# The 32 sample rows in four column groups of TensorE instead of a third tile

### What is the reference?

```
h = x @ w_in                       # 1024 -> 6 x 512: q_a, k_a, v_a, q_b, k_b, v_b
o_a = dilated window attention(q_a, k_a, v_a)     # the sample tokens also read caches
o_b = stick-breaking attention(q_b, k_b, v_b)
out = concat(RMSNorm(o_a), RMSNorm(o_b)) @ w_o    # 1024 -> 1024
x = LayerNorm(alpha * x + out)
x = LayerNorm(alpha * x + FFN(x))  # layer 0: dense SwiGLU, 1024 -> 2816 -> 1024
                                   # layer 1: two of eight experts of 3584
```

### What was edited?

The third tile's passes are taken out of the key and value projections, w_o and down. In the projections one new unit, ahead of the last value chunk, computes the 32 sample rows of all four key and value chunks into the four 32-partition quarters of one bank, one chunk to a quarter; the slots of these chunks are held until then, and VectorE copies the quarters out one by one. In w_o and down, the four quarters of bank 6 are two output halves times two halves of the contraction, and VectorE adds both partial sums to the residual, in two additions for each half instead of one. In down, the four groups are issued at every second contraction step.

```diff
@@ -154,8 +154,26 @@
 DOWN_WHOLE = len(DENSE_CHUNKS) - 2
 MOE_CHUNKS = FFE // CH
 MOE_F = FFE // P
-UNITS_Q, UNITS_KV = FPC, T
-PROJ_UNITS = 2 * UNITS_Q + 4 * UNITS_KV
+
+KV_CHUNKS = (1, 2, 4, 5)
+PROJ_STEPS = [(c, n) for c in range(5) for n in range(T - 1 if c in KV_CHUNKS else FPC)]
+PROJ_STEPS += [("sample", None)] + [(5, n) for n in range(T - 1)]
+PROJ_UNITS = len(PROJ_STEPS)
+SAMPLE_UNIT = PROJ_STEPS.index(("sample", None))
+PROJ_COPIES = PROJ_UNITS + len(KV_CHUNKS) - 1
+WO_UNITS = 2 * (T - 1) + 1
+
+
+def last_use(c):
+
+    return max([x + 1 for x, step in enumerate(PROJ_STEPS) if step[0] == c] + [SAMPLE_UNIT + 1] * (c in KV_CHUNKS))
+
+
+def copied_after(unit):
+
+    layer, x = divmod(unit, PROJ_UNITS)
+    return PROJ_COPIES * layer + x + 1 + (len(KV_CHUNKS) - 1) * (x >= SAMPLE_UNIT)
+
 
 
 KEY_UNITS = [("far", None)] + [x for s in range(GSEQ) for x in (("near", s), ("half", s, 0), ("half", s, 1))]
@@ -485,15 +503,13 @@
 
         for L in range(LAYERS):
             w_in = ins["w_in"][L].rearrange("(k p) f -> p k f", p=P)
-            at = 0
             for c in range(6):
-                at += UNITS_Q if c % 3 == 0 else UNITS_KV
                 chunk((L, "proj", c), PROJ_SLOTS[L][c], w_in[:, :, c * CH:(c + 1) * CH], KD,
-                      (proj_done, PROJ_UNITS * L + at))
+                      (proj_done, PROJ_UNITS * L + last_use(c)))
             w_o = ins["w_o"][L].rearrange("(k p) f -> p k f", p=P)
             for c in range(2):
                 chunk((L, "wo", c), WO_SLOTS[L][c], w_o[:, :, c * CH:(c + 1) * CH], KD,
-                      (wo_done, 2 * T * L + 2 * (T - 1) + c + 1))
+                      (wo_done, WO_UNITS * (L + 1)))
             if L == 0:
                 n = 0
                 wg, wu = (ins[w][0].rearrange("(k p) f -> p k f", p=P) for w in ("w_gate", "w_up"))
@@ -536,7 +552,11 @@
         def projection_used(L, slot):
 
             c = PROJ_SLOTS[L].index(slot)
-            return proj_done, PROJ_UNITS * L + sum(UNITS_KV if x % 3 else UNITS_Q for x in range(c + 1))
+            return proj_done, PROJ_UNITS * L + last_use(c)
+
+        def quarter(h, part):
+
+            return slice(SAMPLE * (2 * h + part), SAMPLE * (2 * h + part) + SAMPLE)
 
         def page_numbers(eng, where):
             return [eng.value_load(pages[0:1, x:x + 1], min_val=0, max_val=ins["cache_sb_k"].shape[1] - 1) for x in where]
@@ -733,7 +753,7 @@
                                src[b, DEC * WID:PAST * WID].rearrange("(a c) -> a c", a=240)).then_inc(shifted, 16)
 
             for L in range(LAYERS):
-                pool.wait_ge(proj_free, PROJ_UNITS * (L + 1))
+                pool.wait_ge(proj_free, PROJ_COPIES * (L + 1))
                 if L == 0:
                     pool.wait_ge(tables_in, 16 * 11)
 
@@ -799,25 +819,28 @@
             for L in range(LAYERS):
 
                 pe.wait_ge(tp_free, tp_at[L, "k"])
-                unit = PROJ_UNITS * L
-                for c in range(6):
-                    w = arrived(pe, (L, "proj", c))
-                    for n in range(UNITS_Q if c % 3 == 0 else UNITS_KV):
-                        if L == 1 and unit - PROJ_UNITS * L < 6:
-                            pe.wait_ge(ffn_added, 6)
-                        if unit >= 6:
-                            pe.wait_ge(proj_free, unit - 5)
-                        b = bank(2 + unit % 6)
+                for unit, (c, n) in enumerate(PROJ_STEPS, PROJ_UNITS * L):
+                    if L == 1 and unit - PROJ_UNITS * L < 6:
+                        pe.wait_ge(ffn_added, 6)
+                    if unit >= 6:
+                        pe.wait_ge(proj_free, copied_after(unit - 6))
+                    b = bank(2 + unit % 6)
+                    if c == "sample":
+                        w = [arrived(pe, (L, "proj", x)) for x in KV_CHUNKS]
                         for k in range(KD):
-                            if c % 3 == 0:
+                            for q in range(len(KV_CHUNKS)):
+                                last = pe.matmul(b[SAMPLE * q:SAMPLE * q + SAMPLE, :], xTv[:, k, SEQ:TOK], w[q][:, k, :],
+                                                 start=k == 0, stop=k == KD - 1)
+                    else:
+                        w = arrived(pe, (L, "proj", c))
+                        for k in range(KD):
+                            if c in KV_CHUNKS:
+                                last = pe.matmul(b, xTv[:, k, n * P:n * P + P], w[:, k, :], start=k == 0, stop=k == KD - 1)
+                            else:
                                 last = pe.matmul(b[:, 0:TOK], w[:, k, n * P:(n + 1) * P], xTv[:, k, :],
                                                  start=k == 0, stop=k == KD - 1)
-                            else:
-                                last = pe.matmul(b[0:ROWS[n], :], xTv[:, k, n * P:n * P + ROWS[n]], w[:, k, :],
-                                                 start=k == 0, stop=k == KD - 1)
-                        last.then_inc(proj_done, 1)
-                        unit += 1
-                pe.wait_ge(proj_free, PROJ_UNITS * (L + 1))
+                    last.then_inc(proj_done, 1)
+                pe.wait_ge(proj_free, PROJ_COPIES * (L + 1))
 
                 for m in range(2):
                     for t in range(T):
@@ -972,13 +995,19 @@
 
                 pe.wait_ge(tp_free, tp_at[L, "mix"])
                 w_o = [arrived(pe, (L, "wo", c)) for c in range(2)]
-                for t in range(T):
+                for t in range(T - 1):
                     for c, w in enumerate(w_o):
                         b = bank(2 + 2 * t + c)
                         for k in range(KD):
-                            last = pe.matmul(b[0:ROWS[t], :], qT[:, k, t * P:t * P + ROWS[t]], w[:, k, :],
-                                             start=k == 0, stop=k == KD - 1)
+                            last = pe.matmul(b, qT[:, k, t * P:t * P + P], w[:, k, :], start=k == 0, stop=k == KD - 1)
                         last.then_inc(wo_done, 1)
+                for k in range(KD // 2):
+                    for c, w in enumerate(w_o):
+                        for part in range(2):
+                            at = KD // 2 * part + k
+                            last = pe.matmul(bank(6)[quarter(c, part), :], qT[:, at, SEQ:TOK], w[:, at, :],
+                                             start=k == 0, stop=k == KD // 2 - 1)
+                last.then_inc(wo_done, 1)
                 src_tok = x_tok
                 token_to_feature(tp_at[L, "mix"], [lambda t: pe.wait_ge(ln_done, 2 * T * L + t + 1)] * T)
                 pe.wait_ge(tp_free, tp_at[L, "mix"] + 6)
@@ -999,6 +1028,16 @@
                     pe.wait_ge(gu_free, DENSE_F)
 
                     def down(f, w, t):
+                        if t == T - 1 and f % 2 == 0:
+                            return None
+                        if t == T - 1:
+                            for h in range(2):
+                                for part in range(2):
+                                    x = f - 1 + part
+                                    last = pe.matmul(bank(6)[quarter(h, part), :], hT[:, x, SEQ:TOK],
+                                                     w[:, x % FPC, h * CH:(h + 1) * CH],
+                                                     start=f == 1, stop=f == DENSE_F - 1)
+                            return last
                         for h in range(2):
                             last = pe.matmul(bank(2 + 2 * t + h)[0:ROWS[t], :], hT[:, f, t * P:t * P + ROWS[t]],
                                              w[:, f % FPC, h * CH:(h + 1) * CH], start=f == 0, stop=f == DENSE_F - 1)
@@ -1009,6 +1048,7 @@
                         for j in range(m):
                             for t in range(T):
                                 last = down(FPC * c + j, w, t)
+                        assert m % 2 == 0
                         last.then_inc(down_done, 1)
                     rest = [(c, m, arrived(pe, (L, "d", c))) for c, m in DENSE_CHUNKS[DOWN_WHOLE:]]
                     for t in range(T):
@@ -1361,6 +1401,12 @@
         def _(v):
             st = Steps(v, dve_step)
 
+            def add_quarters(h, done):
+
+                x = x_tok[0:SAMPLE, T - 1, h * CH:(h + 1) * CH]
+                st.did(v.scalar_tensor_tensor(x, x, ALPHA, bank(6)[quarter(h, 0), :], ALU.mult, ALU.add))
+                v.tensor_tensor(x, x, bank(6)[quarter(h, 1), :], ALU.add).then_inc(done, 1)
+
             def layer_norm(t, base, gb_in, st):
 
                 r = ROWS[t]
@@ -1378,17 +1424,16 @@
 
             for L in range(LAYERS):
 
-                unit = PROJ_UNITS * L
-                for c in range(6):
-                    for n in range(UNITS_Q if c % 3 == 0 else UNITS_KV):
-                        b = bank(2 + unit % 6)
-                        if c % 3 == 0:
-                            v.wait_ge(proj_done, unit + 1)
-                            v.tensor_copy(qT[:, HP * (c // 3) + n, :], b[:, 0:TOK]).then_inc(proj_free, 1)
```

(36 more changed lines are left out.)

### What did one profiled run look like?

How to read it: one execution, slowest core, us unless ns; L and a number is a source line. 1 busy time by engine, 2 the same in 40 slices (tenths; PEclk the granted TensorE clock), 3 DMA queues, 4 the chain that set the end, 5 groups by cost and what they waited for, 6 DMA issues and landing times.

```text
span 2312.9 us, 23828 instructions
## 1 busy us (share of the span) xinstructions
PE 2054.7 (89%) x9394; PEld 915.3 (40%) x9394; DVE 677.1 (29%) x1051; ACT 304.5 (13%) x661; POOL 135.1 (6%) x248
## 2 busy tenths in 40 slices
PE   8988788999999998877889998999998899988783
PEld 4445333677434445433423333233343233422231
DVE  0144623344103135433512212331212322232114
ACT  0045212100000025412100000000000000000000
POOL 0001520000000000440000000000000000000000
PEclk9999867999999999977789998999999899989997
DMA  9266875699959336787239988385777598999992
GB/s 328 93 187 215 258 238 200 240 376 358 367 202 307 127 125 214 261 254 249 93 147 367 350 331 333 146 303 221 287 293 277 206 348 338 354 339 358 393 394 90
DMA packets 227251, 610.83 MB, mean 264 GB/s; under 512 B 13506, under 2 KB 16578, under 8 KB 224066
## 3 DMA queue, kind: packets, MB, share of 16 engines
q1 hardware_dynamic: 207298, 483.17, 57.6%
q0 software_dynamic: 19840, 126.11, 15.8%
HBM read 603.33 MB, written 72.74 MB: 292 GB/s over the span
## 4 chain that ended last, share of the span: by engine, by line
PE 80%; DVE 7%; ACT 4%; DMA 4%; issue 3%; SPq 2%; DVEq 0%; ACTq 0%
PE psum L1071 24%; PE psum L1082 12%; PE psum L996 8%; PE psum L816 7%; PE psum L1003 5%; PE psum L783 5%; PE psum L979 4%; DMA ring<-in_we_up 3%; PE psum L813 3%; PE psum L880 2%; PE psum L1089 2%; SPq L670 2%; PE psum L936 2%; ACT ring L1166 2%; PE psum L1049 2%
## 5 line engine op out<-in xcount | busy, mean ns | idle before, releaser
L1071 PE MATMUL psum<-ring,kv_or_h 128*64 128x512 f32 (+1 forms) x3072 | 604.7, 553 | 22.5 <-DMA ring<-in_we_up 10.8
L1071 PEld LDWEIGHTS psum<-ring,kv_or_h 128*64 128x64 f32 x3072 | 225.7, 140 | 395.0 <-issue 366.5
L1082 PE MATMUL psum<-ring,kv_or_h 128*64 128x512 f32 x1344 | 309.2, 616 | 15.5 <-ACT kv_or_h L1329 12.1
L1679 DVE TENSOR_SCALAR q_or_o<-q_or_o 128x512 f32<-128x512 f32 (+1 forms) x48 | 18.9, 394 | 606.6 <-ACT q_or_o L1322 606.6
L1082 PEld LDWEIGHTS psum<-ring,kv_or_h 128*64 128x64 f32 x1344 | 97.1, 142 | 205.5 <-issue 185.8
L783 PE MATMUL psum<-ident,ring 128*128 128x128 f32 (+1 forms) x952 | 144.7, 294 | 35.6 <-ACT ring L1166 27.8
L996 PE MATMUL psum<-xT,ring 128*128 128x288 f32 x704 | 173.9, 411 | 0.4 <-ACT xT L1177 0.4
L816 PE MATMUL psum<-ring,xT 128*128 128x512 f32 (+1 forms) x384 | 167.2, 594 | 0.0
L996 PEld LDWEIGHTS psum<-xT,ring 128*128 128x128 f32 x704 | 135.5, 193 | 38.4 <-ACT xT L1177 0.5
L783 PEld LDWEIGHTS psum<-ident,ring 128*128 128x128 f32 (+1 forms) x952 | 106.9, 147 | 110.4 <-issue 43.2
L1166 ACT COPY ring<-psum 128x512 f32<-128x512 f32 (+1 forms) x240 | 127.4, 572 | 120.1 <-PE psum L783 120.1
(11 more groups left out here) (214 smaller groups left out, 1329.3 us busy)
## 6 DMA issues: line engine op xcount, KB each, us to landing
ring<-in_we_gate SPq DMA_DIRECT2D x56, 2048.0 KB, 12.9
ring<-in_we_up SPq DMA_DIRECT2D x56, 2048.0 KB, 16.0
ring<-in_we_down SPq DMA_DIRECT2D x56, 2048.0 KB, 15.6
ring<-in_cache_sb_k SPq DMA_DIRECT2D x128, 256.0 KB, 3.4
ring<-in_cache_sb_v POOLq DMA_DIRECT2D x128, 256.0 KB, 3.6
out<-in_cache_swa_k POOLq DMA_DIRECT2D x16, 2040.0 KB, 11.3
out<-in_cache_swa_v POOLq DMA_DIRECT2D x16, 2040.0 KB, 12.1
ring<-in_w_in SPq DMA_DIRECT2D x12, 2048.0 KB, 18.6
```

The lines of the kernel that those rows point to most:

```text
L1071: last = pe.matmul(b[BT * h:BT * h + BT, 0:width], x[:, k % FPC, k // FPC, :], moving, start=k == 0, stop=k == KD - 1)
L1082: last = pe.matmul(b[BT * h:BT * h + BT, :], hT_of[:, j, half, :], f[:, h * CH:(h + 1) * CH], start=first and half == 0 and j == 0, stop=f ...
```

### How long did it take before?

| | |
|---|---|
| median of 3 runs | 2305.43 us (2305.3 to 2305.72) |
| the profiled execution's own time | 2314.72 us |
| its span | 2312.9 us |
| TensorE matmul busy | 2054.7 us, 89% of the span |
| VectorE busy | 677.1 us, 29% |
| ScalarE busy | 304.5 us, 13% |
| TensorE on the chain that ended last | 80% of the span |
| mean DMA rate | 264 GB/s |

### Faster or slower?

Faster: a run takes 3.4% less time than it did.

The kernel takes 2230.32 us, the median of four runs (2224.26 to 2232.64), beside 2305.57 us for the kernel before in the same session. The ratio is 0.9661, 95% interval 0.9629 to 0.9692: 71 to 86 us less.

A forecast was written before the change was run, and what follows sets the result against it. TensorE was taken to set the pace where the change acts. Savings of 42 (key and value), 22 and 3 (down) and 13 (w_o) made 80 us, less 5 taken back: 2231 us predicted, range 2216 to 2252.

The forecast's parts named there:

- A quarter, 112 ns estimated: Third tile's 32-wide matmuls in projections, w_o and down: 112 ns each at full clock instead of about 440, instruction count unchanged.
- Key and value, 42 us: Key and value projections: 128 matmuls at 112 instead of 440 ns each, 42 us saved.
- Down, 22 and 3 us: Dense down: first 64 of 88 narrow matmuls save 22 us; the end, 14 instead of 17 us, saves 3.
- w_o, 13 us in two layers: Behind w_o's second tile: two norms and added additions on VectorE, 13.6 instead of 20.2 us, 6.6 saved per layer.
- The 5 us taken back: Deduction of 5 us from the gain, for changing group forms in down and lower clock behind longer gaps.
- the 450 ns that the prediction started from: Dense down before the change: 264 instructions took 118.74 us, 450 ns each, the base for its 22 us.
- Slots that come free later: Key chunks' slots free later, but weights and first cache tiles lie far enough ahead: no cost counted.
- The way to slower, 2312 us: Four groups run one behind the other at 440 ns each, plus added adds and later loads: about 2312 us, chance 0.03.

### Why was the prediction right?

The prediction said 2231 us, from TensorE's time in the third tile cut to a quarter and a part of it given back to the norms; measured were 2230.32 us.

**The main cause.** The 32-row pass used to take about 440 ns for each instruction, as long as a full tile's. Now four such passes run at once in four column groups of TensorE, and the kernel fell from 2305.57 to 2230.32 us. What shows it: with the same 64 instructions merely issued chunk by chunk, the sample unit of the projections took 22.52 us in place of 7.00, and with two groups at a time 12.18. With w_o alone put back into three tiles, its stretch took 6.2 and 5.7 us longer in the two layers. Down was not put back alone; its part is read from its stretch. The count of instructions stayed the same and the duration of one within 1%; only their overlap changed.

**A quarter, 112 ns estimated.** The prediction took 112 ns for an instruction at full clock from one stretch of the attention scores at half clock (223 ns). The trace of the kernel before could have shown it directly: in layer 1 the same 16 instructions ran near full clock, in 1.96 us, 122 ns each.

```profile
963.64 1.96 PE L880 MATMUL psum<-ring 128*32 128x512 f32 x16
...
963.60:965.60 2.00, 2.00 (x37) 0.95 0.39 141
```

After the change an instruction came to 7.07 us / 64 = 110 ns at full clock. The gain over 434 ns is 3.9 times. The Trainium skill's page "TensorEngine Tiling (Array Packing)", section "Theoretical Speedup", gives up to 4 times for a dimension of at most 32; this trace comes within 2% of that in a run of 64 instructions.

**Key and value, 42 us.** The prediction had 128 instructions at 440 less 112 ns. TensorE's busy time there fell from 56.4 to 14.1 us, by 42.3. The two stretches fell by 21.7 and 22.6 us, 44.3. Of the surplus of 2.0 us, 1.3 lie in the first query chunk of layer 1 (18.78 to 17.49 us, granted clock 0.84 to 0.90).

**Down, 22 and 3 us.** The prediction had 22 us for the first 64 of the 88 narrow instructions and 3 us for the end, where the second tile's norm comes into sight. The stretch from its first matmul to the next stage fell by 25.5 us. The steps in which the forms alternate, before and after:

```profile
596.52:683.96 87.44, 87.44 (x192) 1.00 0.70 266
...
563.04:627.59 64.55, 64.55 (x193) 1.00 0.90 346
```

They saved 22.9 us and the end 2.6. TensorE alone saved 41.0 - 11.3 = 29.7 us in the 32-wide form; a part of that was given back at the end. From the last matmul of the second tile, at 648.40, to the next stage it took 14.8 us, where 14 were expected.

**w_o, 13 us in two layers.** The prediction had 13.6 us from the second tile to the next stage; it took 14.2. The stretches fell by 6.8 and 5.5 us. The profile after shows why it is not the 20.5 us of TensorE: the chain leaves TensorE at the second tile and runs through two norms and four additions on VectorE, with no gap above 0.03 us between them. The third tile's 14 us had covered the norm of the second; the 3.6 us that are left of them do not. With w_o alone put back into three tiles the stretches went up by 6.2 and 5.7 us, not by 10.

**The 5 us taken back.** The prediction took 5 us off for the change between group forms in down and for a lower clock behind the longer gaps. The change of forms cost nothing more than before. One round of 16 wide and 8 narrow instructions now takes 7.06 + 1.00 us, where 429 ns for a wide one (27.47 us for 64 in the projections) and a quarter of it for a narrow one make 7.72, so its two changes cost 0.34 us. The same page of the Trainium skill, section "Key Properties", says that a change of tiling mode drains TensorE; this trace agrees that a change costs time, and no run shows that it is a drain. But the kernel before alternated twice as often, 8 wide and 4 narrow, and paid about as much each time: 87.44 us / 16 = 5.47 us, where 12 times 429 ns make 5.15. So the price lay already in the 450 ns that the prediction started from, and half of the changes went.

The lower clock did come, at the transposes ahead of the next stage. Down, before and after, from the first of these 16 instructions:

```profile
719.25:722.15 2.90, 1.85 (x16) 0.88 0.49 163
...
659.62:663.20 3.58, 3.13 (x16) 0.50 1.11 364
```

TensorE had stood idle for 7.5 us ahead of them, where it was 3.0 before. From the first of them to the next stage it took 3.6 us in place of 2.9. The query chunk behind them got it back: its clock was 0.90, where it was 0.84 before, and it took 1.3 us less.

The terms without the deduction made 80 us; the stretches of the three stages fell by 44.3, 25.5 and 12.3 us, 82.1 together. The two profiled executions are 82.1 us apart, the medians 75.3. The profiled execution of the kernel before was 9 us above its median, that of the kernel after 2 us above. The interval of the ratio (71 to 86 us) holds both, and the runs do not settle which is nearer. That the forecast came within 1 us of the median is in part luck: no stretch shows the 5 us that bring it there.

**Slots that come free later.** The key and value chunks are held until the sample unit, and the loads behind them wait; the prediction put this at nothing. Nothing came of it: TensorE's list of waits in layer 0's attention after the change names ScalarE, VectorE and its own issue, and no load. Its two longest (who waited for whom: us in total, times, longest):

```profile
PE psum L803 <- ACT ring L1206: 13.3, 24, 2.9
PE psum L881 <- ACT ring L1206: 11.9, 16, 2.6
```

**The way to slower, 2312 us.** The prediction gave a chance of 0.03 to a slower kernel, if the four groups ran one behind the other. It did not happen because the kernel issues the groups in turn; issued chunk by chunk, three quarters of the gain in that unit are lost (15.5 of 27.8 - 7.0 = 20.8 us).

### What carries over to other kernels?

A tile of 32 rows cost TensorE a full pass over the weights here, and four such passes shared the time of one when each went to its own 32 partitions of PSUM and the groups were issued in turn, with at most four instructions (two float32 matmuls) of one group in a row. Price the gain at the chain, not at TensorE's busy time: a short last tile may be the cover for the norm of the tile before, as in w_o, where 12 of 20.5 us were left. The stretch to watch is the one from the last wide tile to the next stage.

### What did the runs show of the hardware?

Not expected was how coarse the turns may be. The same 64 instructions in four groups, at full clock, with a different number of instructions of one group in a row (us on the chain; instructions that start within 40 ns of the one ahead of them count as one start with it):

| in a row | us | separate starts |
|---|---|---|
| 2 | 7.00 | 16 |
| 4 | 7.07 | 16 |
| 8 | 15.78 | 36 |
| 16 | 22.52 | 52 |

With two groups in turn, then the other two, it was 12.18 us and 28 starts. Separate starts follow one another about 430 ns apart, by the trace. With 2 or 4 in a row every start is of four instructions. With 8, the first four instructions start alone, then come 28 pairs, and the last four start alone. With 16, twelve start alone, and four pairs come at each change of group.

One reading fits all five orders, and it gave the times for 4 and 8 in a row before these were run: up to four instructions of one column group may be outstanding without holding up those of another group behind them, and a fifth holds up all that follows. The numbers follow from it; the queue itself is not seen in the trace.

The Trainium skill's page "TensorE: Matmul & The Clock Gate", section "The mechanism", says that matmuls start and end strictly in program order. Across column groups these traces do not agree. With 4 in a row, the first four starts of the unit lie within 40 ns, while instructions of one group start 429 ns apart in the chunk-by-chunk order. So the four are of four groups, and the second instruction of the first group starts behind the first of the last group, which stands eleven places later in the program.
